# Loading the first tile's gate weights in four column quarters beside all of x

**Trace summary.** How to read it: one execution, slowest core, us unless ns; L and a number is a source line. 1 busy time by engine, 2 the same in 40 slices (tenths; PEclk the granted TensorE clock), 3 DMA queues, 4 the chain that set the end, 5 groups by cost and what they waited for, 6 DMA issues and landing times.

```text
span 1893.4 us, 27080 instructions; the slowest of 8 cores (1890.9 to 1893.4 us)
## 1 busy us (share of the span) xinstructions
PE 1849.1 (98%) x9032; PEld 866.6 (46%) x9032; DVE 835.0 (44%) x1510; ACT 624.2 (33%) x1124; POOL 624.2 (33%) x805
## 2 busy tenths in 40 slices
PE   5999999999999999999999999999999999999998
PEld 2454444444445544444444544444444444444443
DVE  5534561344653455223554445423366344633325
ACT  3265133122426504222233541422222553241122
POOL 2527523122053751222104574222302366321120
PEclk9999999999999999999999999999999999999999
DMA  8974674474866467547676557646668545753442
GB/s 190 163 129 71 164 145 73 84 139 85 190 103 109 90 145 145 86 65 139 108 169 114 84 103 176 114 70 109 122 138 142 95 91 86 156 90 53 81 67 89
DMA packets 128821, 216.28 MB, mean 114 GB/s; under 512 B 97904, under 2 KB 97904, under 8 KB 112176
## 3 DMA queue, kind: packets, MB, share of 16 engines
q0 software_dynamic: 18512, 134.49, 43.2%
q1 hardware_dynamic: 110176, 80.07, 16.7%
HBM read 304.70 MB, written 17.83 MB: 170 GB/s over the span
## 4 chain that ended last, share of the span: by engine, by line
PE 88%; POOL 7%; issue 2%; DVE 1%; DMA 1%; ACT 1%; POOLq 0%; DVEq 0%; SPq 0%; ACTq 0%
PE ps L406 86%; POOL ptmp L988 3%; POOL pbf L993 1%; POOL ptmp L992 1%; POOL stat L967 1%; PE ps L412 1%; DMA cfs<-cf 1%; DMA ring<-wall 1%; DVE stat L818 0%; PE ps L462 0%; ACT ps L630 0%; PE ps L454 0%; PE ps L453 0%; PE ps L441 0%; DVE mem L756 0%
## 5 line engine op out<-in xcount | busy, mean ns | idle before, releaser
L406 PE MATMUL ps<-ring,hT 128*128 128x512 bf16 x2048 | 452.5, 380 | 1.6 <-DMA ring<-wall 1.4
L406 PE MATMUL ps<-sgh,ring 128*128 128x512 bf16 x2048 | 445.3, 379 | 0.0
L406 PE MATMUL ps<-ring,mem 128*128 128x512 bf16 x2048 | 444.0, 379 | 0.0
L782 DVE TENSOR_TENSOR gx<-ps,gx 128x512 f32<-128x512 f32 x320 | 219.4, 689 | 222.9 <-PE ps L406 222.7
L406 PEld LDWEIGHTS ps<-ring,mem 128*128 128x128 bf16 x2048 | 200.3, 98 | 241.7
L406 PEld LDWEIGHTS ps<-sgh,ring 128*128 128x128 bf16 x2048 | 200.0, 98 | 238.7
L406 PEld LDWEIGHTS ps<-ring,hT 128*128 128x128 bf16 x2048 | 199.3, 98 | 235.0 <-issue 4.7
L705 ACT ACTIVATE scr<-ps 128x512 f32<-128x512 f32 x256 | 152.9, 597 | 457.2 <-PE ps L406 457.2
L406 PE MATMUL ps<-hT,ring 128*128 128x512 bf16 x1280 | 296.7, 380 | 4.4 <-ACT uh L683 4.4
L1020 POOL DMA_DIRECT2D ring<-wall x125 | 72.1, 577 | 607.3 <-PE ps L406 588.9
L927 DVE TENSOR_TENSOR mem<-scr 128x512 bf16<-128x512 f32 x128 | 88.6, 692 | 353.1 <-ACT scr L705 353.1
(11 more groups left out here) (89 smaller groups left out, 1381.6 us busy)
## 6 DMA issues: line engine op xcount, KB each, us to landing
ring<-wall POOLq DMA_DIRECT2D x125, 1024.0 KB, 11.2
gx<-x SPq DMA_DIRECT2D x40, 512.0 KB, 7.5
out<-gx SPq DMA_DIRECT2D x31, 512.0 KB, 3.7
vzx<-x SPq DMA_DIRECT2D x24, 512.0 KB, 8.1
ring<-wpf POOLq DMA_DIRECT2D x3, 1024.0 KB, 7.0
cst<-ang SPq DMA_DIRECT2D x4, 512.0 KB, 15.1
rows<-rows SPq DMA_DIRECT2D x3, 512.0 KB, 14.7
uh<-rows SPq DMA_DIRECT2D x3, 512.0 KB, 22.0
```

Source lines behind the costliest of these rows:

```text
L406: ins = pe.matmul(out, lhsT=lhsT, rhs=rhs, start=i == 0, stop=i == len(pairs) - 1)
L782: dve.tensor_tensor(out=x_, in0=bank(*name)[:], in1=x_, op=ALU.add).then_inc(free(*name)[0], 1)
```

**Old kernel.**

- time, median of 3 runs: 1901.35 us (1899.79 to 1902.21)
- the profiled execution: 1894.96 us
- its span, slowest core: 1893.4 us
- TensorE matmul busy: 1849.1 us, 98%
- VectorE / ScalarE / GpSimd busy: 44% / 33% / 33%
- share of TensorE in the chain that ended last: 88%

**Reference program.**

```python
def hybrid_layer(x, ...):                   # x: 8 x 4096 x 1024, float32
    h = rmsnorm(x, ln_mix)
    z = h @ w_in                            # 1024 x 5632: q | k | v | g | pu | gate_logits
    qh = rotary(q, pos) * 128 ** -0.5
    kh = rotary(k, pos)
    ret = retention_chunkwise(qh, kh, vh)   # 4 heads, chunks of 128 positions
    y_ret = (silu(g) * group_norm(ret) * gn_gain) @ w_ret_up
    y_pool = multiscale_pool(pu, pool_w, pool_scale) @ w_pool_up
    gates = sigmoid(gate_logits + b_gate)
    x = x + (gates[:D] * y_ret + gates[D:] * y_pool) @ w_o
    h2 = rmsnorm(x, ln_mlp)
    return x + square(relu(h2 @ w_up)) @ w_down
# out = rmsnorm(hybrid_layer(x), ln_final)
```

**Patch.** In the first tile, the two gate chunks are laid out in HBM by column halves (the host does this), and each half, a quarter of the gate's columns, has its own load and semaphore. All of x is issued without a wait for weights. TensorE goes through a fixed list of transposes and 256-column groups; ScalarE applies silu to a quarter into a float32 buffer that lies in `mem`, and VectorE multiplies by the gain row later, per 512 columns. q and k of the first tile run in two passes. In tiles 1 to 3 a gate product reads its 512 columns as two runs of 256. The decay table is split off the constants and loaded later; GpSimd issues chunk 2 (q) amid the norm's little operations.

```diff
+FIRST = (("T", 0), (0, 0), ("T", 1), (0, 1), ("T", 2), (0, 2), (1, 0), (1, 1), ("T", 3), (1, 2), (0, 3), ("T", 4), (1, 3),
+         (0, 4), (1, 4), (2, 0), (2, 1), (2, 2), ("T", 5), (2, 3), (0, 5), (1, 5), (2, 4), ("T", 6), (2, 5), (0, 6), (1, 6),
+         (2, 6), (3, 0), (3, 1), (3, 2), ("T", 7), (3, 3), (0, 7), (1, 7), (2, 7), (3, 4), (3, 5), (3, 6), (3, 7))
+SQUARE_AT = {(0, 1): 3, (0, 2): 4, (1, 2): 5, (2, 1): 6, (2, 5): 7}
...
             for tb in range(NTB):
-                if tb == 2:
-                    sp.wait_ge(l_ring[0], 16)
                 sp.dma_start(out=xr[tb], in_=x_block(0, tb)).then_inc(l_x0[tb], 16)
                 if tb == 0:
                     sp.dma_start(out=ident[:], in_=id_d).then_inc(l_id, 16)
-                    sp.dma_start(out=cf[:], in_=cf_d).then_inc(l_cf, 16)
-            load_row(0)
+                    sp.dma_start(out=cf[:, 0:116], in_=cf_d[:, 0:116]).then_inc(l_cf, 16)
+                if tb == 5:
+                    load_row(0)
             load_angles(0)
             sp.wait_ge(l_ring[3], 16)
+            sp.dma_start(out=cf[:, 116:628], in_=cf_d[:, 116:628]).then_inc(l_dec, 16)
...
+            def first_product(j, tb):
+                i, half = divmod(j, 2)
+                w = ring[i][:, :].rearrange("p (h k c) -> p h k c", h=2, k=8)[:, half]
+                pb = claim("first", j, tb)
+                if tb == 0:
+                    pe.wait_ge(l_first[j], 16)
+                pe.wait_ge(*free("n1", 0, tb))
+                gemm(pb[:, 0:256], [(hT[:, kc, tb * 128:(tb + 1) * 128], w[:, kc, :]) for kc in range(8)], full("first", j, tb)[0])
+
+            def gate_product(w, s, i, tb):
+                pb = claim("g", s, i, tb)
+                gemm(pb[:].rearrange("p (h c) -> p h c", h=2), [(hT[:, kc, tb * 128:(tb + 1) * 128], w[:, :, kc, :]) for kc in range(8)],
+                     full("g", s, i, tb)[0])
...
+                if s == 0:
+                    for j, tb in FIRST:
+                        if j == "T":
+                            norm1T(0, tb)
+                        else:
+                            first_product(j, tb)
...
+                if s == 0:
+                    for tb in range(NTB):
+                        rows(wq, tb, "q", s, tb)
+                    wk = weights(s, C_K)
+                    for tb in range(NTB):
+                        rows(wk, tb, "k", s, tb)
...
-            load(0, 0)
+            for j in range(4):
+                i, half = divmod(j, 2)
+                pool.dma_start(out=ring[i][:, half * 2048:(half + 1) * 2048], in_=wall_d[i][:, half * 2048:(half + 1) * 2048],
+                               max_dma_last_dim=4096).then_inc(l_first[j], 16)
             pool.wait_ge(s_init, 2)
             for tb in range(NTB):
-                if tb == 6:
-                    pool.wait_ge(l_x0[6], 16)
-                    load(0, 1)
+                if tb == 4:
+                    load(0, 2)
                 norm1_rstd(0, tb)
-            load(0, 2, 3)
+            load(0, 3)
...
+    for c in (C_G, C_G + 1):
+        wall[c] = wall[c].reshape(128, 8, 2, 256).transpose(0, 2, 1, 3).reshape(128, 4096)
```

More of the change, by code:

```diff
@@ L58, with rotation @@
               ("ga", 2, 0), ("ga", 2, 1), ("ga", 3, 0), ("ga", 3, 1))
+FIRST = (("T", 0), (0, 0), ("T", 1), (0, 1), ("T", 2), (0, 2), (1, 0), (1, 1), ("T", 3), (1, 2), (0, 3), ("T", 4), (1, 3),
+         (0, 4), (1, 4), (2, 0), (2, 1), (2, 2), ("T", 5), (2, 3), (0, 5), (1, 5), (2, 4), ("T", 6), (2, 5), (0, 6), (1, 6),
+         (2, 6), (3, 0), (3, 1), (3, 2), ("T", 7), (3, 3), (0, 7), (1, 7), (2, 7), (3, 4), (3, 5), (3, 6), (3, 7))
+SQUARE_AT = {(0, 1): 3, (0, 2): 4, (1, 2): 5, (2, 1): 6, (2, 5): 7}
+def rotation(s, j, tb):
+    return 2 * NTB * s + (NTB * j + tb if s == 0 else 2 * tb + j)
 def psum_groups():
@@ L90, in psum_groups @@
     for s in range(NT):
-        for i in range(2):
-            for tb in range(NTB):
[L93 to L98, removed]
+        if s == 0:
+            for j, tb in FIRST:
+                if j == "T":
+                    n1(0, tb)
+                else:
+                    big("first", j, tb)
+            for tb in range(NTB):
+                big("q", s, tb)
+            for tb in range(NTB):
+                big("k", s, tb)
+        else:
+            for i in range(2):
+                for tb in range(NTB):
+                    big("g", s, i, tb)
+            for tb in range(NTB):
+                big("q", s, tb)
+                big("k", s, tb)
         n = 0
@@ L199, in build_program @@
         l_cf, l_id, l_pw, l_mix = sem("l_cf"), sem("l_id"), sem("l_pw"), sem("l_mix")
+        l_dec = sem("l_dec")
+        l_first = [sem("l_first%d" % j) for j in range(4)]
         t_n1 = [sem("t_n1_%d" % i) for i in range(NTB)]
@@ L226, in build_program @@
         sg = sgh[:, :].rearrange("p (b c) -> p b c", b=NTB)
+        silu0 = mem[:, :].bitcast(F32).rearrange("p (b c) -> p b c", b=NTB)
         h2T = sgh[:, :].rearrange("p (k t) -> p k t", k=8)
@@ L285, in last_group @@
             s, c = divmod(p, NCH)
+            if s == 0 and c < 2:
+                return ("first", 2 * c + 1, 7)
             if c < 2:
@@ L322, in transpose_q @@
             def transpose_q(s, tb):
-                sp.wait_ge(s_rot, 2 * NTB * s + 2 * tb + 1)
+                sp.wait_ge(s_rot, rotation(s, 0, tb) + 1)
                 sp.dma_start_transpose(out=qT[:, tb], in_=qrot[:, tb, :]).then_inc(t_q[tb], 16)
@@ L328, in transpose_k @@
                     sp.wait_ge(s_sqf, NTB * s)
-                sp.wait_ge(s_rot, 2 * NTB * s + 2 * tb + 2)
+                sp.wait_ge(s_rot, rotation(s, 1, tb) + 1)
                 sp.dma_start_transpose(out=kT[:, tb], in_=krot[:, tb, :]).then_inc(t_k[tb], 16)
@@ L361, in sync_program @@
             for s in range(NT):
-                for tb in range(NTB):
-                    transpose_q(s, tb)
-                    transpose_k(s, tb)
+                if s == 0:
+                    for tb in range(NTB):
+                        transpose_q(s, tb)
+                    for tb in range(NTB):
+                        transpose_k(s, tb)
+                else:
+                    for tb in range(NTB):
+                        transpose_q(s, tb)
+                        transpose_k(s, tb)
                 if s < NT - 1:
@@ L400, in weights @@
                 p = s * NCH + c
-                pe.wait_ge(l_ring[p % NRING], 16 * (p // NRING + 1))
+                pe.wait_ge(l_ring[p % NRING], 16 * (p // NRING + (p % NRING > 1)))
                 return ring[p % NRING][:, :].rearrange("p (k c) -> p k c", k=4 if c == C_POOL else 8)
@@ L467, in tensor_program @@
             for s in range(NT):
[L468 to L482, removed]
+                if s == 0:
+                    for j, tb in FIRST:
+                        if j == "T":
+                            norm1T(0, tb)
+                        else:
+                            first_product(j, tb)
+                else:
+                    for i in range(2):
+                        weights(s, C_G + i)
+                        w = ring[(s * NCH + i) % NRING][:, :].rearrange("p (h k c) -> p h k c", h=2, k=8)
+                        for tb in range(NTB):
+                            if i == 0:
+                                pe.wait_ge(t_n1[tb], 16 * s)
+                            gate_product(w, s, i, tb)
+                wq = weights(s, C_Q)
+                if s > 0:
+                    wk = weights(s, C_K)
                 if s == 0:
                     pe.wait_ge(s_init, 4)
-                for tb in range(NTB):
-                    rows(wq, tb, "q", s, tb)
-                    rows(wk, tb, "k", s, tb)
+                if s == 0:
+                    for tb in range(NTB):
+                        rows(wq, tb, "q", s, tb)
+                    wk = weights(s, C_K)
+                    for tb in range(NTB):
+                        rows(wk, tb, "k", s, tb)
+                else:
+                    for tb in range(NTB):
+                        rows(wq, tb, "q", s, tb)
+                        rows(wk, tb, "k", s, tb)
                 wv0, wv1 = weights(s, C_V0), weights(s, C_V1)
@@ L574, in norm1_a @@
                 act.wait_ge(*x_loaded(s, tb))
-                if tb >= 2 and s == 0:
-                    act.wait_ge(*full("n1", 0, tb - 2))
-                elif tb >= 2:
+                if tb >= 2 and s > 0:
                     act.wait_ge(t_n1[tb - 2], 16 * s)
-                act.activation(out=xn[tb % 2], in_=x_src(s, tb), func=AF.Square, accum_out=ssq[0][:, tb:tb + 1]).then_inc(s_sq1, 1)
+                elif tb >= 4:
+                    act.wait_ge(s_sq1, tb - 3)
+                squares = pbf[:, tb % 4, :] if s == 0 else xn[tb % 2]
+                act.activation(out=squares, in_=x_src(s, tb), func=AF.Square, accum_out=ssq[0][:, tb:tb + 1]).then_inc(s_sq1, 1)
             def norm2_a(s, tb):
@@ L648, in scalar_program @@
                 if s == 0:
-                    for tb in range(4):
```

(74 more changed lines are left out.)

**After the run.** About level: a run takes 0.33% more time than it did.

| | before | after |
|---|---|---|
| time, median | 1901.79 us | 1907.95 us |
| ratio after to before, 95% interval | | 1.0033 (1.0022 to 1.0045) |
| the profiled execution | 1894.96 us | 1920.96 us |
| spans of the eight cores in it | 1890.9 to 1893.4 us | 1892.8 to 1919.4 us |
| last silu of the first tile's gates starts, core 7 | 55.50 us | 57.17 us |

Four of the 17 executions of each kernel took 2033 us or more; the ratio and its interval leave them out.

A forecast was written before the change was run, and what follows sets the result against it. The prediction took the kernel's start to be bound by data and their order: gates ending 8.8 us earlier, less 1.3 us, gave a gain of 7.5 us and 1893.9 us, 8 in 10 between 1889.5 and 1899.3 us.

The forecast's parts named there:

- What moves the start of q moves the end.: First tile to kernel end: TensorE is busy nearly all the time from q's start, so gates ending 8.8 us earlier carries through.
- The last x block lands near 34.5 us, and some seven quarter groups remain after its eviction.: First stage: block 7's eviction 5.9 us after its square, then seven groups, 6.1 us; gates end near 46.5 us.
- the sum of bytes for two chunks and x: First-stage loads: two chunks 13.5 us, x and the row of gains 16.2 us, together 29.7 us, begun near 2 us.
- I take 1.3 us off: First stage: allowance for 256-column groups not exactly half the wide time and early bursts; gain forecast 7.5 us.
- The later tiles read the same columns in two runs, at no cost.: Tiles after the first: reading the gate columns in two runs was foreseen to cost nothing.
- The risk that I named: First stage: weight queue crowds out x, last block at 47 us, q near 59 us, kernel 1905 us; slower: 0.08.

**Why the prediction was wrong.**

**The main cause.** The kernel became slower by 0.33% because the first scores of the first tile wait for the DMA transpose of k's first block, on some of the cores; the slowest core sets the time. In the traced execution core 0 and core 7 stood 9.9 and 10.3 us at 95 us; core 0 took 1908.0 us, and core 1, without the wait, 1892.8 us. In the twelve other executions that the ratio counts, the spans of cores 4 to 7 fall in two groups, 1890.1 to 1896.7 us and 1904.6 to 1906.6 us, and eight of the twelve have a core in the second. In the remaining four the slowest is one of cores 0 to 3, 1903.0 to 1905.0 us at a mean clock of 0.990; no trace shows whether it waited. The two passes put that transpose ninth in SyncE's queue, behind 1 MB of gain rows and q's eight transposes, so it is issued at 83.7 to 89.0 us instead of 59.5 to 62.2 us, on six cores within 3 us of GpSimd's issue of two 1 MB weight chunks. Issued 2 us or more ahead of them it lands in 2.4 us there; level with them or behind, in 13 to 17.5 us in the traces. With the row loads alone moved behind the transposes the kernel took 1895.9 us, 0.9999 (0.9989 to 1.0010) of the kernel before on the same chip; with q and k alternating again, 1896.04 us against 1895.63 us; with the two weight chunks alone made to wait for that transpose, 1.0011 of the kernel before (1.0000 to 1.0022), and no core waited. Conversely, with the q chunk alone loaded later, the transpose came behind the chunks on all eight cores, all waited 8.0 to 11.5 us, and the kernel took 1911.67 us in its one execution.

The size of the loss belongs to the chip. A waiting core is some 14 us longer, but the median rose by 6.2 us: it was 1901.79 us before, and cores 0 to 3, at clocks near 0.99 in most of these executions, are long there even where no core from 4 to 7 shows the wait. That they set the time of the kernel before is likely but not shown.

The Trainium skill, "DMA: Bandwidth & Descriptors", section "Queues, rings and completion order", says that each DMA engine goes round between the queues it has work for, a packet at a time, and takes one queue's descriptors in order. The traces fit this: the transpose lands in 2.4 us with no weight chunk in flight and takes 17.5 us beside two of them. The turns themselves no run shows.

**"What moves the start of q moves the end."** This step, from the end of the gates to the end of the kernel, failed: a wait 38 us after q's start, which the kernel before did not have, decided the outcome. I had noted that q and k run in two passes and only asked whether their weights come in time. I did not follow the two passes to the transposes, whose queue and whose readers were in the same diff.

**"The last x block lands near 34.5 us, and some seven quarter groups remain after its eviction."** This is the step that failed in the first stage. The gates were to end near 46.5 us, 8.8 us earlier than 55.3; the last silu starts at 57.17 us, 1.7 us later than in the kernel before. The last block landed at 40.3 us on core 7, as q's chunk was loaded beside x, which the sum of bytes for two chunks and x left out; with q's chunk issued later it landed at 33.4 us, near the forecast. But the data were not the bound: with the q chunk moved behind x, with two quarters held back, and even with three of the four quarters not loaded, the last silu stayed between 53.9 and 58.7 us. In the kernel after, that block was squared at 43.25 us, 3 us after it landed, since its square stands in ScalarE's order behind the silu of the 18th of the 32 groups; its eviction ended at 50.66 us, and the seven groups behind it took about as long as forecast. I had timed the data and taken TensorE to keep up with it. Its own list, from the first group on, takes 44.7 us on core 7. 32 groups of 0.873 us (six of them from 43.48 to 48.72 us) make 27.9 us, seven sets of transposes at 0.44 us (36.24 to 36.68 us) 3.1 us, the waits for evictions just behind a transpose 6.0 us, those for a scaled block 1.3 us. Of the rest, 6.4 us, some 5.2 us are slower work before 26.83 us: groups of 1.87 us at 12.46 and 17.81 us, transposes of 1.01 instead of 0.61 us. The granted clock reads 1.00 there; why this work is slow was not tried. The start came 8 us earlier, at 12.46 instead of 20.49 us, and the list, which interleaves every block with one fixed order of squares, transposes, evictions and silus, gave it back. That the list is the bound follows by exclusion and from this sum; no run changed the list.

**"I take 1.3 us off" for slow early groups.** Under-sized. They and the early transposes account for some 5.2 us by the sum above, and the waits for evictions for 6.0 us that I had not counted at all.

**"The later tiles read the same columns in two runs, at no cost."** No cost shows: with the row loads moved, all else as in the change, the time is level with the kernel before.

**The risk that I named** (the weight queue crowding out x, 1905 us) gave nearly the right time by luck. The last x block landed at 40.3 us, not 47, and did not hold TensorE up; what the weight queue delayed was a transpose at 88 us.

What stays open: with the rows moved the gates still end some 3 us later than before (last silu at 57.2 us against 54.2 us, means of the eight cores), yet the time is equal (mean spans 1892.6 against 1892.0 us). Part of it comes back in later waits: those of TensorE for ScalarE's copies to `uh` sum to 3.6 to 3.8 us a core instead of 4.4 to 5.0 us. The rest is not settled. Nor was a list tried in which each transpose stands a group or two ahead of its first reader.

**What to carry to other kernels.**

When work is put in another order, follow it to the last reader through every queue that it passes, DMA transposes included. Ask what else will be in flight when each piece is issued. A transfer that has 14 us of slack in one place of a queue can have none in another, and on eight cores the one that loses the race sets the time. Before counting on data that arrive earlier, add up the engine's own list from its first instruction, with the waits that its order forces; if that sum is as long as the stage is now, earlier data buy nothing.

**What the runs showed that I had not expected.**

- The same transpose of 128x512 values took 2.4 us or 13 to 17.5 us to land, and a difference of 3 us between its issue and that of two weight chunks decided which; issued 0.4 to 0.6 us ahead of them it took 5.6 to 8.0 us.
- The loss came core by core: in one execution, with two gate quarters loaded later, one core took 1905.4 us and seven took 1888.9 to 1893.9 us.
- 128x256 matmuls run at 0.109 us each when they follow one another (0.873 us for eight), 128x512 at 0.217 us: two narrow groups cost 1% more than a wide one, so the width was not what failed.
- A pair of cores can run at a granted clock of 0.81 for a stretch of an execution whose other cores stand at 1.00: cores 6 and 7 of the traced execution from 1830 us to the end, cores 4 and 5 from 30 to 90 us.
